# Four modulation sections moved from VectorE products to TensorE rows, and shift units between the first tape's key units

### Which function is being tuned?

```python
mod_x = jnp.einsum('bd,lde->lbe', jax.nn.silu(c), w_ada) + b_ada[:, None, :]
mod_c = jnp.einsum('d,lde->le', jax.nn.silu(c_ctx), w_ada)[:, None, :] + b_ada[:, None, :]
...
sh1x, sc1x, g1x, sh2x, sc2x, g2x = jnp.split(mod_x[l], N_MOD, axis=-1)
sh1c, sc1c, ... = jnp.split(mod_c[l], N_MOD, axis=-1)
hx = _modulate(_rmsnorm(xs, norm1_g[l]), sh1x, sc1x)
hc = _modulate(_rmsnorm(cs, norm1_g[l]), sh1c, sc1c)
... # keys of all tokens, gates, mLSTM in two directions, spatial gating, merge
xs = xs + g1x[:, None, :] * out_x
xs = xs + g2x[:, None, :] * _swiglu(_modulate(_rmsnorm(xs, norm2_g[l]), sh2x, sc2x), w_ff1[l], w_ff3[l], w_ff2[l])
return _rmsnorm(xs, final_g)
```

### What does the change do?

All six sections are made as scale 1 and shift 1 were: 48 units of `w_ada` in row form, four matmuls each with the stationary `cs32` (128 x 32), into bank 7. The 32 products on VectorE, `cBx` and its two broadcast matmuls go. The first four shift units come between the key units of the first tape, g1 between the jobs of tapes 3 and 4, sh2 behind the query and behind the first half of u, sc2 between the halves of gb and ga, g2 behind the halves of o. ScalarE, not VectorE, copies the six row results out of bank 7. The stream's order changes to match; its length does not. The query's four heads share two banks, the scores rotate through three banks instead of four, and `Wown` is made earlier, since bank 7 now belongs to the modulation in between. The own tokens' square sums move from bank 7 to bank 6, behind the first job of the second tape.

```diff
 def stream_order():
     seq = [("sc", i) for i in range(KT)]
     for i in range(4):
-        seq += [("xt0", i), ("wk", i)]
+        seq += [("xt0", i), ("wk", i), ("sh", i)]
     seq += [("xt1", i) for i in range(KT // KCH[1][3])]
-    seq += [("sh", i) for i in range(KT)]
+    seq += [("sh", i) for i in range(4, KT)]
     seq += [("xt2", i) for i in range(KT // KCH[2][3])]
-    seq += [("ada", n) for n in ADA_KEYS]
+    seq += [("g1", i) for i in range(2)]
     seq += [("xt3", i) for i in range(KT // KCH[3][3])]
-    seq += [("ada", n) for n in ADA_POOL]
-    seq += [("wq", i) for i in range(4)]
-    for pair in (("u", "vb"), ("gb", "ga")):
-        for half in range(2):
-            seq += [(kind, 4 * half + i) for kind in pair for i in range(4)]
-    seq += [("ada", n) for n in ADA_MID] + [("o", i) for i in range(8)] + [("ada", n) for n in ADA_SCORES]
+    seq += [("g1", i) for i in range(2, KT)]
+    seq += [("wq", i) for i in range(4)] + [("sh2", i) for i in range(4)]
+    seq += [("vb", i) for i in range(4)] + [("u", i) for i in range(4)] + [("sh2", i) for i in range(4, KT)]
+    seq += [("vb", i) for i in range(4, 8)] + [("u", i) for i in range(4, 8)]
+    for n, (kind, half) in enumerate((("gb", 0), ("ga", 0), ("gb", 1), ("ga", 1))):
+        seq += [(kind, 4 * half + i) for i in range(4)] + [("sc2", 2 * n + i) for i in range(2)]
+    seq += [("o", i) for i in range(4)] + [("g2", i) for i in range(4)]
+    seq += [("o", i) for i in range(4, 8)] + [("g2", i) for i in range(4, KT)]
     seq += [("xn", c) for c in PH_ORDER[:CC]] + [("pb", i) for i in range(8)]
-    seq += [("xn", c) for c in range(MIX_FIRST)]
-    for n, c in zip(ADA_LAST, range(MIX_FIRST, LC)):
-        seq += [("ada", n), ("xn", c)]
-    seq += [("ada", n) for n in ADA_LAST[LC - MIX_FIRST:]]
+    seq += [("xn", c) for c in range(LC)]
...
 # TensorE
             def modulation(kind, k):
                 un = (kind, k)
+                nth = MODS.index(kind)
+                if k == 0 and nth:
+                    pe.wait_ge(*((s["a1_made"], 1), (s["b1_made"], 2), (s["m2_made"], 1), (s["m2_made"], 2),
+                                 (s["m2_made"], 3))[nth - 1])
                 pe.wait_ge(*arrived(un))
                 for q in range(4):
                     i = mm(B[7][32 * q:32 * q + 32, 0:256], cs32[:, k, :], raw_of(un)[:, q * 256:(q + 1) * 256],
                            start=(k == 0), stop=(k == KT - 1))
...
-            pe.wait_ge(s["ones_set"], 2)
-            pe.wait_ge(s["cond_in"], 16)
-            for n in range(2):
-                i = mm(B[5 + n][:, :], one_row[:, :], cond_row[:, n * HALF:(n + 1) * HALF], start=True, stop=True)
-                i.then_inc(s["first_pe"], 1)
...
                         for j in range(KJOBS):
                             key_job(cc, j, range(ui * kts, (ui + 1) * kts))
-                else:
-                    for j in range(KJOBS):
-                        key_job(cc, j, range(KT))
+                        modulation("sh", ui)
+                    continue
+                for j in range(KJOBS):
+                    key_job(cc, j, range(KT))
...
+                    if cc == 1 and j < 2:
+                        for k in range(4 + 2 * j, 6 + 2 * j):
+                            modulation("sh", k)
+                    if cc == 1 and j == 2:
+                        modulation_columns("sh")
+                    if cc >= 2 and j:
+                        modulation("g1", 4 * (cc - 2) + j - 1)
...
             project("u", 0, 2, h_own)
+            for k in range(4, KT):
+                modulation("sh2", k)
             pe.wait_ge(s["mx_made"], 1)
             mm(B[5][0:HD, 0:P], mx[:, :], ident, start=True, stop=True).then_inc(s["mxT_done"], 1)
+            modulation_columns("sh2")
             pe.wait_ge(s["dG_made"], 1)
+            pe.wait_ge(s["m2_made"], 2)
...
             project_whole("gb", 0, 2, h_whole)
+            pe.wait_ge(s["MB_read"], 2)
+            for k in range(2):
+                modulation("sc2", k)
             pe.wait_ge(s["gelu_vb"], 2)
             project("ga", 0, 0, h_own)
+            for k in range(2, 4):
+                modulation("sc2", k)
...
             for c in range(NCH):
-                if c >= 4:
-                    pe.wait_ge(s["S_out"], c - 3)
+                if c >= 3:
+                    pe.wait_ge(s["S_out"], c - 2)
 # ScalarE
+            def rows_of_sums(kind):
+                act.wait_ge(*taken((kind, KT - 1)))
+                if MODS.index(kind):
+                    act.wait_ge(s["cols_made"], MODS.index(kind))
+                nc.scalar.copy(modrow[:, :], B[7][:, 0:256]).then_inc(s["rows_out"], 1)
+
             square(0, 0)
-            for n in range(2):
-                act.wait_ge(s["first_pe"], n + 2)
-                go(cBx[:, n * HALF:(n + 1) * HALF], B[5 + n][:, :], ACT.Silu).then_inc(s["silu_c"], 1)
+            rows_of_sums("sc")
...
             keys_high(1, [2, 3])
-            root(1, B[7][:, 0:W], rbo[:, :], W)
+            keys_high(2)
+            root(1, B[6][:, 0:W], rbo[:, :], W)
+            rows_of_sums("sh")
+            root_of(1)
             act.wait_ge(s["b1_made"], 2)
             act.wait_ge(s["k_done"], KJOBS)
             nc.scalar.copy(xa_hi[0][:, :, NCTX:NCTX + 2], b1[:, :, :]).then_inc(s["b_hi"], 1)
-            keys_high(2)
-            root_of(1)
 # VectorE
-            def ada(n):
-                un = ("ada", n)
-                dve.wait_ge(*arrived(un))
-                done, value = taken(un)
-                v.scalar_tensor_tensor(products(), raw_of(un)[:, :], 1.0, cBx[:, :], ALU.mult, ALU.mult,
-                                       accum_out=mod[:, n:n + 1]).then_inc(done, 1)
...
+            def section(kind, dst, at):
+                nth = MODS.index(kind)
+                dve.wait_ge(s["cols_made"], nth + 1)
+                cols = B[7][:, 256:272].rearrange("p (s q c) -> p s q c", s=2, c=2)[:, :, :, 0]
+                v.tensor_tensor(dst.rearrange("p (q s) -> p s q", s=2), cols,
+                                bada[:, at:at + KT].rearrange("p (q s) -> p s q", s=2), ALU.add).then_inc(s["m2_made"], 1)
...
             for job in range(KJOBS, 2 * KJOBS):
                 evacuate(job)
-                if job == KJOBS + 1:
-                    ada_tiles(ADA_KEYS)
             keys_low(3)
-            ada_tiles(ADA_POOL[:3])
...
             for job in range(2 * KJOBS, 3 * KJOBS):
                 evacuate(job)
-                if job % 2:
-                    ada_tiles(ADA_POOL[3 + (job - 2 * KJOBS) // 2 * 2:][:2])
...
             conv_c(3)
-            ada_tiles(ADA_MID)
...
+            section("sc2", a2[:, :], SC2)
             low_of("o", 0, 8)
-            ada_tiles(ADA_SCORES)
+            section("g2", gcol[:, 1, :], G2)
...
-            for n, c in zip(ADA_LAST, range(MIX_FIRST, LC)):
-                ada(n)
+            for c in range(MIX_FIRST, LC):
                 low(("xn", c))
-            last = ada_tiles(ADA_LAST[LC - MIX_FIRST:])
```

More of the change, by code:

```diff
@@ L58 @@
 CTX_TILES = (0, 1, 4, 5, 6, 7, 2, 3)
-ADA_KEYS, ADA_POOL = tuple(range(G1, G1 + 3)), tuple(range(G1 + 3, G1 + 10))
 BY_ROWS = (0, 1, 4, 5, 2, 3, 6, 7)
-ADA_MID = tuple(range(G1 + 10, G1 + 16))
-ADA_SCORES = tuple(range(G1 + 16, G1 + 24))
-ADA_LAST = tuple(range(G1 + 24, ADA))
 MIX_FIRST = 3
+MODS = ("sc", "sh", "g1", "sh2", "sc2", "g2")
 def sq_steps(cc, ui):
@@ L135 @@
 WHOLE = ("wq", "vb", "gb", "pb")
-SPLITS = [u for u in SEQ if u[0] not in ("ada", "sc", "sh") and u[0] not in WHOLE and not u[0].startswith("xt")]
+SPLITS = [u for u in SEQ if u[0] not in MODS and u[0] not in WHOLE and not u[0].startswith("xt")]
 SPLIT = {u: n for n, u in enumerate(SPLITS)}
@@ L298, in build_program @@
     sg = sb_at("sg", [P, D], sgs)
-    junk = [sb("junk%d" % b, [P, D], BF16) for b in range(2)]
+    junk = [sb("junk%d" % b, [P, P], BF16) for b in range(2)]
     junk_a = sb("junk_a", [P, HALF], BF16)
@@ L313, in build_program @@
     one_eps = sb("one_eps", [P, 2])
-    mod = sb("mod", [P, ADA])
     cst2 = sb("cst2", [P, KT, 2])
-    modrow = sb_at("modrow", [P, 256], c0 + 32832)
-    cs32 = sb_at("cs32", [P, KT, 32], c0 + 33856)
+    modrow = sb("modrow", [P, 256])
+    cs32 = sb("cs32", [P, KT, 32])
     a1 = sb("a1", [P, 2, KT])
@@ L446, in _ @@
                 sp.dma_start(raw_of(un)[:, 0:width(un)], src).then_inc(raw_in[slot], 16)
-                if un == ("ada", ADA_LAST[0]):
+                if un == ("xn", MIX_FIRST):
                     sp.wait_ge(s["used"], after(("o", 7)))
@@ L514, in modulation, with modulation_columns @@
                 i.then_inc(made[PLACE[un][0]], 1)
-            def modulation_columns(nth):
-                pe.wait_ge(s["first_dve"], 1 + nth)
+            def modulation_columns(kind):
+                nth = MODS.index(kind)
+                pe.wait_ge(s["rows_out"], nth + 1)
                 for e2 in range(2):
@@ L521, in modulation_columns @@
                            start=True, stop=True)
```

(107 more changed lines are left out.)

30 lines of the change are left out of this document (5 added, 25 removed).

### What does the profiler show before the change?

One profiled execution on the slowest core, in us unless ns is written; L12 is line 12 of the kernel. 1 busy time (PEld: TensorE's weight loads), 2 busy tenths in 40 slices (PEclk: granted clock), 3 DMA queues, 4 the chain that ended last, 5 costly groups with the idle time before them and its releaser, 6 DMA issues.

```text
span 505.3 us, 6865 instructions; the slowest of 8 cores (498.8 to 505.3 us)
## 1 busy us (share of the span) xinstructions
PE 425.9 (84%) x1982; PEld 321.9 (64%) x1982; DVE 382.2 (76%) x628; ACT 267.2 (53%) x404; POOL 30.5 (6%) x20
## 2 busy tenths in 40 slices
PE   2679798878968989548999969998799599999992
PEld 0269587878935445337654458887767388888871
DVE  1064613899777948688878999899987879999984
ACT  1083505424535443558617573217767487878772
POOL 0000000000000000000004444410000000000000
PEclk9999999789779999777999999999999899999997
DMA  7995383585295499627793923793899999999961
GB/s 216 299 272 192 113 248 99 158 261 167 79 259 177 148 293 311 212 83 250 243 326 141 319 109 116 247 311 112 288 321 315 348 290 312 340 342 316 332 241 43
DMA packets 33302, 116.88 MB, mean 231 GB/s; under 512 B 3953, under 2 KB 4209, under 8 KB 33266
## 3 DMA queue, kind: packets, MB, share of 16 engines
q1 hardware_dynamic: 33266, 116.45, 71.3%
HBM read 115.91 MB, written 0.52 MB: 230 GB/s over the span
## 4 chain that ended last, share of the span: by engine, by line
PE 48%; DVE 26%; issue 11%; ACT 7%; DMA 5%; SPq 1%; DVEq 1%; ACTq 0%
PE bank L472 36%; DVE wlo L1281 4%; PE bank L494 3%; DVE cv L1442 3%; DMA raw<-wts 3%; DMA early<-wts 3%; DVE junk L1304 2%; DVE t L1677 2%; ACT whi L924 2%; PE bank L626 2%; DVE xa_lo L1324 1%; ACT xa_hi L959 1%; PE bank L512 1%; DVE acc L1344 1%; DVE T L1687 1%
## 5 line engine op out<-in xcount | busy, mean ns | idle before, releaser
L1281 DVE TENSOR_TENSOR wlo<-raw,whi 128x1024 fp32r<-128x1024 f32 x118 | 142.9, 1240 | 31.6 <-ACT whi L924 29.9
L924 ACT CAST whi<-raw 128x1024 fp32r<-128x1024 f32 x124 | 128.3, 1051 | 54.2 <-PE bank L472 26.4
L472 PE MATMUL bank<-xa_hi,whi 128*128 128x396 f32 (+2 forms) x128 | 43.9, 343 | 5.2 <-DVE gT L1364 5.2
L1304 DVE SCALAR_TENSOR_TENSOR junk<-raw,cBx 128x1024 bf16<-128x1024 f32 x32 | 43.2, 1392 | 3.7 <-DMA raw<-wts 3.7
L472 PE MATMUL bank<-xa_lo,whi 128*128 128x396 f32 (+2 forms) x128 | 42.6, 333 | 0.0
L472 PE MATMUL bank<-xa_hi,wlo 128*128 128x396 f32 (+2 forms) x128 | 42.5, 332 | 0.0
L472 PE MATMUL bank<-whi,h2T_hi 128*128 128x512 f32 x88 | 35.1, 399 | 3.3 <-DVE h2T_lo L1809 3.3
L472 PE MATMUL bank<-P_hi,whi 128*128 128x512 f32 x80 | 32.4, 406 | 4.3 <-DVE T L1706 4.3
L472 PE MATMUL bank<-whi,h2T_lo 128*128 128x512 f32 x88 | 34.8, 395 | 0.0
L472 PE MATMUL bank<-wlo,h2T_hi 128*128 128x512 f32 x88 | 34.7, 395 | 0.0
L494 PE MATMUL bank<-raw,hown 128*128 128x512 f32 x64 | 31.1, 641 | 3.9 <-DMA raw<-wts 3.9
(11 more groups left out here) (305 smaller groups left out, 863.1 us busy)
## 6 DMA issues: line engine op xcount, KB each, us to landing
raw<-wts SPq DMA_DIRECT2D x188, 512.0 KB, 7.6
raw<-xnat SPq DMA_DIRECT2D x10, 512.0 KB, 8.8
raw<-xtc SPq DMA_DIRECT2D x8, 396.0 KB, 14.9
early<-wts SPq DMA_DIRECT2D x6, 512.0 KB, 15.4
gain<-gains SPq DMA_DIRECT2D x3, 512.0 KB, 10.6
raw<-xtc SPq DMA_DIRECT2D x4, 264.0 KB, 2.5
raw<-xtc SPq DMA_DIRECT2D x2, 512.0 KB, 7.3
hown<-xot SPq DMA_DIRECT2D x1, 528.0 KB, 17.8
```

The source lines that it names most:

```text
L472: i = mm(dst, lhs[a], rhs[b], start=(first and step == 0), stop=(last and step == 2))
L924: nc.scalar.copy(whi[n % NSPLIT][:, :], raw_of(un)[:, :]).then_inc(s["hi_made"], 1)
L1281: v.tensor_sub(lo[:, :], raw_of(un)[:, :], hi[:, :].bitcast(F32)).then_inc(made[PLACE[un][0]], 1)
L1304: v.scalar_tensor_tensor(products(), raw_of(un)[:, :], 1.0, cBx[:, :], ALU.mult, ALU.mult, accum_out=mod[:, n:n + 1]).then_inc(done, 1)
```

### What were the times without the change?

| | before |
|---|---|
| median of 3 runs | 510.93 us (510.15 to 541.5) |
| profiled execution: its own time, its span | 506.88 us, 505.3 us |
| cores in it | 498.8 to 505.3 us |
| TensorE (PE) busy | 425.9 us, 84% |
| TensorE weight load (PEld) busy | 321.9 us, 64% |
| VectorE (DVE) busy | 382.2 us, 76% |
| ScalarE (ACT) busy | 267.2 us, 53% |
| GpSimd (POOL) busy | 30.5 us, 6% |
| HBM read | 115.91 MB, 230 GB/s over the span |

### What was expected?

VectorE and TensorE were taken to set the end in turns up to about 300 us, then TensorE almost alone. Terms of -4.5, -3 and -1.5 summed to -9, from 510.9 to about 502; plus one for bank 7: 503 us, range 494 to 513.

### Faster or slower?

New time over old: 1.0625, so slower.

| | before | after |
|---|---|---|
| median of 4 runs | 510.54 us | 542.09 us (541.56 to 542.88) |
| ratio, 95% interval | 1 | 1.0625 [1.0602, 1.0649] |
| profiled execution's span | 505.3 us | 540.5 us |
| TensorE busy | 425.9 us | 448.2 us |
| VectorE busy | 382.2 us | 339.3 us |

The account below looks back on a forecast made before the run.

Parts of the forecast that it names:

- Removed work: On VectorE: 32 products, 43.2 us busy, are removed, but only some 10 us of them are on the chain of waits.
- Price of a unit on TensorE: On TensorE: each unit becomes four narrow matmuls and costs 0.48 us, so 32 units cost 15.3 us.
- The start and the tapes: Start: condition row's broadcast and a SiLU go, -4.5 us; tapes from 75 to 126 us: gate units against shorter waits, -3.
- From there to the denominators' product: From 126 to 265 us: 24 units add 11.5 us against 13 us of waits recovered, net -1.5 us.
- waits on bank 7: Added to the sum: 1 us for waits on bank 7, which now passes between sections.
- The rival that it named: Added loads arrive before vb's and u's weights; TensorE waits some 8 us, kernel takes about 516 us; no separate chance given.
- Behind them: After 302 us: TensorE runs almost alone, with eight VectorE products beside it; nothing counted.

### Why was the prediction wrong?

The prediction was 503 us, slightly faster; the kernel took 542.1 us, 1.0625 times the kernel before. The main cause, in short: the loads of u, on which ScalarE's queue stands, were issued too late, as the new order put eight units ahead of them and their slots were held until TensorE came to their tenants. Mending order and slots alone, with all the work of the change kept, brought the ratio to 1.0227. Three points of the kernel cut it into stretches: the gates product behind the fourth tape, the first score, and the product that spreads the diagonals of the denominators. Point by point:

- **Removed work.** It said that 43.2 us of products leave VectorE and that few of them set the end. VectorE's busy time fell from 382.2 to 339.3 us. This held.
- **Price of a unit on TensorE.** It said 0.48 us for four matmuls. Four units in a row took 1.91 us after the change, which is 0.48; a unit alone between two key jobs took 0.57. This held nearly.
- **The start and the tapes.** It took 4.5 us off the start and 3 us off the last two tapes. The first key product did start 2.6 us sooner (28.65 us, not 31.24), but by the end of the second tape the kernel was 2.4 us behind (87.08 us, not 84.64): the sums of the own tokens' squares, which had filled 2.0 us of a gap in which TensorE waited for the second tape, now stand behind that tape's first job and took 3.7 us on the path (62.3 to 66.0 us). The last two tapes then took 33.9 instead of 40.4 us, eight gate units included, and the waits for gT (5.2 us) were gone; that VectorE was free to empty the banks fits this, and was not run apart. Up to the gates product 5.5 us were won, where 7.5 were forecast.
- **From there to the denominators' product: the step that failed.** It set 11.5 us of added matmuls against 13 us of waits recovered, a net of -1.5 us, and 1 us for waits on bank 7. The stretch grew by 36.1 us (24.3 up to the first score, 11.8 behind it). Of the waits that it meant to win, those for the low parts, the sigmoid and the weights fell from 21.4 to 10.5 us, but TensorE's waits for six other things (`lf`, `dg`, `Wown`, the row sums, the diagonals, `mx`) came to 33.3 us. It counted the added loads but gave them no price in the sum. The rival that it named, added loads in line before those of vb and u, at 8 us and 516 us in all, outside its range of 494 to 513, came nearest: late loads cost some 20 us. But it had TensorE wait for them, and TensorE's own waits for weights fell from 5.0 to 2.2 us; it was ScalarE that waited.
- **Behind them.** It counted nothing after 302 us. The stretch from the denominators' product to the raw tokens grew by 1.8 us, with that product itself at 6.36 instead of 3.69 us, and the rest of the kernel by 2.9 us, which no run explains.

The main cause is that loads were issued too late, by the order of the stream and by slots held too long. Before, u's units came directly behind the query's, and with six slots the first two of them took slots that VectorE's products had freed during the tapes. After, four shift-2 units and four vb units stand ahead of u. Its first two units take the slots of the last two of those shift-2 units and the next two those of vb units, and TensorE frees all of these, in its own order, only behind the query. ScalarE's casts of u and ga kept their place in its queue; it stood before them for 50.7 us in all (8.7 before), 34.0 of them before u's and once for 20.5 us, and with it the gate values behind them, for which TensorE waited 10.5 us. The Trainium skill, Perfetto Trace Analysis, "Per-engine timelines", says that ScalarE and VectorE take their instructions strictly in order; the trace agrees, as the copy of the gates, whose product was done over 20 us before, ran only behind the two casts.

The runs show it from four sides. With u's four units put directly behind the query's again, and all of shift 2 behind the first half of u, the ratio fell from 1.0625 to 1.0409; with a seventh ring slot alone to 1.0419; with both to 1.0227. By the ratios that is 20 of the 31.5 us (the traced stretch became 15.4 us shorter), with every load and every matmul of the change still there. Without the loads of 24 modulation units, their matmuls kept, one run gave 1.016. The rivals fell as the main cause. With the matmuls of those units cut from 256 to 16 columns and their loads kept, TensorE was idle for 42.6 us of the stretch to the first score, no less than the 39.8 us of the change as it is, and the stretch took 133.2 us; with the matmuls kept and the loads left out it took 111.6 us on the same chip. So TensorE's added time was not it. And the kernel with order and slot mended moved the same 28.7 MB in 115.8 instead of 131.2 us, at a DMA share of 0.81 instead of 0.69, so bandwidth was not it.

A second cause stands behind the first score, 11.8 us, where the sum had 3.8 us of matmuls and 1 us for bank 7. The eight gate-2 units cost 3.7 us there (shown by narrowing them, 44.3 to 40.6 us). Most of the rest hangs on lending bank 7 to the modulation. The scores rotated through three banks, not four, and VectorE had to read gate 2's columns, which TensorE makes only behind the whole of the projection o, before it could build the diagonals that TensorE waits for next. Four banks and a later read together took 5.8 us out of that stretch and brought the ratio from 1.0625 to 1.0485. How the 5.8 us divide was not run apart; the traces show the wait of 4.0 us gone, and the scores at 10.8 instead of 12.7 us (9.3 before the change). In the scores the bank is not parted from the clock, which was 0.58 in the first 6.3 us of them in the change and 0.84 over all of them with four banks.

What stays open: about 9 us of the first stretch (115.9 us with order and slot mended, 107.0 before). Sixteen modulation units lie in it, 7.7 us of matmuls. TensorE was idle for 24.8 us of the stretch before, 39.8 us in the change and 24.3 us with order and slot mended, while its busy time stayed 9.3 us above the kernel before: once the loads come in time, what is left has the size of the added matmuls. That they are its price is argued and was not tried, nor was a kernel with all three repairs.

### What carries over to other kernels?

A product that moves to another engine takes its buffer slot along. Ask who will free the slot, in what order that engine comes to it, and what is loaded behind it; with six slots and engines that take their work in order, a unit freed late delays every load behind it, and the bytes and the busy times will not show it. A free DMA share (0.69 here) beside late loads is the sign. When units are put ahead of a unit that a chain of engines must prepare, move the preparation's place in the queues too, or keep that unit in front (only the second was run here). And read a changed order of loads as a term of the sum with its own price, worked out from how many units stand between the load and the release of its slot.

### What did the hardware show that was not expected?

A unit of four matmuls with a 128x32 stationary into four strips took 0.48 us in a row of units, while one record of them (two a matmul) lasts 0.38 us: eight records in little more than the time of one. The Trainium skill, TensorEngine Tiling (Array Packing), "Tiling Modes", calls them four tiles that work in parallel, and says that a change of the mode drains the array; the trace agrees with the first, and a lone unit between full-size matmuls at 0.57 instead of 0.48 us would fit the second, which no run isolates.

A short wait can cost more than its length. Behind the 4.0 us that TensorE waited for the diagonals of the denominators, the product of eight records took 6.36 us at a granted clock of 0.57, near the lower level of 1.2 GHz; with VectorE's read of gate 2 moved behind the diagonals, the wait was gone and the product took 3.55 us at 1.00. The first scores also ran slowly: in the 8.2 us ahead of them TensorE was busy for 4.5, and their first 6.3 us ran at 0.58, where before the change the first 3.7 us of the scores ran at 0.97.

```profile
244.00:252.20 8.20, 4.46 (x32) 2.98 (x31) 5.04 (x13) 4.26 (x6) 0.00 (x0) 0.91 0.39 140
252.20:258.50 6.30, 6.30 (x34) 6.30 (x35) 1.37 (x3) 1.76 (x3) 0.00 (x0) 0.58 0.00 0
...
296.50:302.80 6.30, 6.30 (x9) 2.72 (x10) 2.62 (x5) 2.47 (x5) 0.00 (x0) 0.57 0.41 163
```

These are stretches of the kernel after: busy us of TensorE, its weight loads, VectorE, ScalarE and GpSimd, then the granted clock, the DMA share and GB/s. The kernel before did about as little ahead of its scores (busy for 3.8 of 8.5 us) and ran them at 0.97, so what TensorE did just before does not alone tell when the clock falls.
